# A two-layer block on one core: GpSimd's split of the weights in one instruction per slot, and another place for two steps in VectorE's order

## The chip, the cores and the metric

The kernel runs on one core of one Trainium2 chip. The metric is the time of one execution on the device in microseconds. The core has five engines with programs of their own: TensorE (PE; PEld is its loading of weights), VectorE (DVE), ScalarE (ACT), GpSimd (POOL) and SyncE (SP). They meet only through semaphores. Each engine runs its own instructions in the order of its program.

## The reference

A sequence of 512 tokens with 1024 features goes through two blocks in float32.

- Block 1: RMS norm, one input projection, then two branches. The first is attention with 12 heads of 64 in three dilated windows. The second is a state-space mixer in 8 groups: a causal convolution of 4 taps and a SiLU over x (two chunks of 128 features per group), B and C; a chunked scan with decays; the gate `y = (scan + d_skip * x) * silu(z)`; an RMS norm of y over the 256 features of a group; and an output projection. The branches are gated, added, projected and added to the input. A feed-forward layer of 4096 hidden features with squared ReLU follows.
- Block 2: RMS norm, a projection into a gated convolution of 31 taps and a retention with 4 heads, an output projection, a gated feed-forward layer of 2816 hidden features, and a last gated projection with a second input.

For one group g the norm that is moved by the change is

```python
yg = y.reshape(b, s, SSM_GROUPS, SSM_INNER // SSM_GROUPS)
yg = yg * lax.rsqrt(jnp.mean(yg * yg, axis=-1, keepdims=True) + RMS_EPS)
y = yg.reshape(b, s, SSM_INNER) * norm_w.astype(jnp.float32)
```

## The kernel before

Activations lie with features on the partitions and the 512 tokens along the row. All weights come as one stream of slots: a slot is eight tiles of 128x128, 128x1024 numbers in all, and `RING = 4` slots lie in SBUF at a time. Each projection is done with three matmuls per tile, since a number is split into a high half (rounded for TensorE) and the rest: `w_hi * u_hi`, `w_hi * u_lo`, `w_lo * u_hi` (`exact`, lines 340 to 342). A unit is one slot's eight tiles, 24 matmuls of 512 columns.

A slot passes through four engines. SP loads it into `raw` once `lo_done` says that the slot's former content is used (line 299). ACT rounds it to `w_hi` (`split`, line 785) and counts `hi_done`. GpSimd waits for that, subtracts, `w_lo = raw - w_hi` (line 314, in two halves of 512 columns), and counts `lo_done`. TensorE waits for `lo_done` before it uses the slot. ACT makes the split of a slot when the matmuls that used its place in the ring are over, several units ahead of its use.

In the state-space part the order of all engines is written out by hand, group by group. For group g TensorE runs (`ssm_group`): the transposes of x and B and the product of B and C; `y_spread(g-1)`, which puts the norm factors of group g-1 into bank 6; job x0 of group g+1 (`between(0)`); the state sums; job x1 of group g+1 (`between(1)`); then the heads of group g in two pairs. Pair 0 writes bank 6, and so waits for `y_normed` of group g-1:

```python
for pair in range(2):
    heads = (2 * pair, 2 * pair + 1)
    if g and pair == 0:
        pe.wait_ge(sem("y_normed"), g * 2)
```

Pair 1 writes bank 7. Behind pair 0 comes job B, behind pair 1 job C, and then the two jobs of z. In groups 0 and 1 an attention output `ap` of six tiles follows each of the first four jobs. Jobs alternate between banks 0 and 1 in the order of the stream. So in groups 0 and 1 x0 and x1 of the next group share a bank, with `ap` in the other; from group 2 on x0 and x1 have different banks. In group 7 the jobs between are gate projections.

VectorE's steps per group: `group_inputs` (reads the transposes), `z_silu`, `y_norm(g-1)` (two instructions of 128x512, line 1677: `y_g` times weight times bank 6), `kernels` (products for the heads), `states_on` (the running state, eight short instructions, behind ACT's `first_state`), `conv4` (three taps of 128x512 that read the job's bank and then free it with `out_free`; the first tap is ACT's, line 898), `silu` (line 1533, behind ACT's tanh of line 907; it reads two SBUF tiles), `y_gate`, `y_sum`, `y_factors`. ACT's steps lie between in an order of their own; in groups 0 and 1 it evicts `ap` (line 843) before it goes on, and the tanh for `silu(g+1, 0)` comes after the eviction of the second `ap`.

In block 2 VectorE does the 31 taps of the convolution (line 1862, two SBUF tiles in) and the products of the retention, while the stream of slots goes on.

Of the kernel before, what the change touches and what calls it, by code (L numbers as in the profile page):

```python
# [7 lines left out]
F32 = mybir.dt.float32  # L8
F32R = mybir.dt.float32r
ALU = mybir.AluOpType  # L10
ACT = mybir.ActivationFunctionType

P = 128
# [5 lines left out]
RING = 4  # L19
TILES = 8  # L20
# [18 lines left out]
def group_jobs(g):  # L39
    return [(part, g) for part in ("x0", "x1", "B", "C", "z0", "z1")]  # L40
# [90 lines left out]
def block_program(nc, weights, x, p, vectors, constants, att_tables, ret_tables, acs_dram, out):  # L131
# [3 lines left out]
    def place(name, shape, dt=F32, at=None):  # L135

        size = 4 * int(np.prod(shape[1:]))
        offset = top[0] if at is None else at
        if at is None:
            top[0] += (size + 31) // 32 * 32  # L140
        return nc.alloc_sbuf_tensor_at(name, shape, dt, offset=offset)


    raw = place("raw", [P, RING, TILES * P])
    w_hi = place("w_hi", [P, RING, TILES * P], F32R)
    w_lo = place("w_lo", [P, RING, TILES * P], F32R)
# [94 lines left out]
    def sem(name):  # L241
        if name not in sems:
            sems[name] = nc.alloc_semaphore(name)
        return sems[name]
# [3 lines left out]
    hi_done, lo_done, slot_inside = sem("hi_done"), sem("lo_done"), sem("slot_ended_inside_output")  # L248
# [8 lines left out]
    def v(name, k=0, n=1):  # L257
        return vec[:, VEC[name] + k:VEC[name] + k + n]
# [23 lines left out]
    with block:  # L282


        @block.sync
        def _(sp):
            for c in range(0, C8, 2):
                sp.dma_start(xs[:, c:c + 2, :], x[:, c:c + 2, :]).then_inc(x_landed[c // 2], 16)
            sp.dma_start(vec[:], vectors).then_inc(sem("const_landed"), 16)
            sp.dma_start(cst[:], constants).then_inc(sem("const_landed"), 16)  # L290
            stream = weights[0:SLOTS // RING * RING].rearrange("(g r) p n -> g r p n", r=RING)
            for s in range(RING):
                sp.dma_start(raw[:, s, :], stream[0, s]).then_inc(landed[s], 16)
            sp.dma_start(dist[:], att_tables).then_inc(sem("dist_landed"), 16)
            with sp.Fori(1, SLOTS // RING) as g:
                for s in range(RING):

                    sp.wait_ge(lo_done, g * RING + (s + 1 - RING))
                    sp.dma_start(raw[:, s, :], stream[g, s]).then_inc(landed[s], 16)
            for u in range(SLOTS // RING * RING, SLOTS):  # L300
                sp.wait_ge(lo_done, u + 1 - RING)
                sp.dma_start(raw[:, u % RING, :], weights[u]).then_inc(landed[u % RING], 16)
            for c in range(C8):
                sp.wait_ge(sem("odd_result_ready" if c % 2 else "result_ready"), c // 2 + 1)
                sp.dma_start(out[:, c, :], xs[:, c, :]).then_inc(sem("stored"), 16)
            sp.wait_ge(sem("stored"), 16 * C8)


        @block.gpsimd
        def _(pool):  # L310

            def low_half(slot, n):
                w = slice(n * TILES * P // 2, (n + 1) * TILES * P // 2)
                return nc.gpsimd.tensor_tensor(w_lo[:, slot, w], raw[:, slot, w], w_hi[:, slot, w].bitcast(F32),  # L314
                                               ALU.subtract)

            with pool.Fori(0, SLOTS // RING) as g:
                for s in range(RING):
                    pool.wait_ge(hi_done, g * RING + (s + 1))
                    low_half(s, 0)  # L320
                    low_half(s, 1).then_inc(lo_done, 1)
            for u in range(SLOTS // RING * RING, SLOTS):
                pool.wait_ge(hi_done, u + 1)
                low_half(u % RING, 0)
                low_half(u % RING, 1).then_inc(lo_done, 1)

            for c in range(1, C8, 2):
                pool.wait_ge(sem("y_scaled"), 4 * C8 + c + 1)
                nc.gpsimd.tensor_tensor(xs[:, c, :], xs[:, c, :], pj[:, c, :], ALU.add)\
                    .then_inc(sem("odd_result_ready"), 1)  # L330
# [975 lines left out]
        def _(dve):  # L1306
# [223 lines left out]
            def silu(g, j):  # L1530
                dve.wait_ge(sem("tanh_done"), g * 4 + j + 1)
                now = 4 * (g % 2) + j
                stt(out=post[:, now, :], in0=th[:, j % 2, :], scalar=1.0, in1=post[:, now, :],
                    op0=ALU.add, op1=ALU.mult).then_inc(sem("silu_done"), 1)

            def conv4(g, j):

                job, now = JOBS[group_jobs(g)[j]], 4 * (g % 2) + j
                at = VEC["conv4"] + (4 * g + j) * (CONV4 + 1)
                dve.wait_ge(sem("first_tap"), g * 4 + j + 1)  # L1540
                for back in range(1, CONV4):
                    tap = at + CONV4 - 1 - back
                    if back > 1:
                        dve.drain()
                    last = stt(out=post[:, now, back:T], in0=ps[job.bank][:, 0:T - back], scalar=vec[:, tap:tap + 1],  # L1545
                               in1=post[:, now, back:T], op0=ALU.mult, op1=ALU.add)
                last.then_inc(out_free[job.bank], 1)
                dve.drain()
                nc.vector.memset(tiny[:, 61:62], 0.0).then_inc(sem("conv4_done"), 1)
# [11 lines left out]
            for step in range(QB * PAIRS):  # L1561
                i, s = divmod(step, QB)
# [61 lines left out]
            def kernels(g, heads):  # L1624
                for h in heads:
                    dve.wait_ge(sem("decay_exp"), g * 4 + h + 1)
                    tt(decay[:, h, :], decay[:, h, :], gm[:].rearrange("p c t -> p (c t)"), ALU.mult)\
                        .then_inc(sem("kernel_ready"), 1)
                    dve.wait_ge(sem("bc_exp"), g * 4 + h + 1)
                    tt(bc[:, h, :], bc[:, h, :], post[:, 4 * (g % 2) + 3, :], ALU.mult).then_inc(sem("c_decayed"), 1)  # L1630
# [14 lines left out]
            def y_gate(g, j):  # L1645

                dve.wait_ge(sem("y_done"), 2 * g + j + 1)
                skip = half[:, 16 + 2 * g + j:17 + 2 * g + j]
                stt(out=y_g[:, j, :], in0=post[:, 4 * (g % 2) + j, :], scalar=skip, in1=ps[6 + j][:],
                    op0=ALU.mult, op1=ALU.add)  # L1650
                dve.drain()
                tt(y_g[:, j, :], y_g[:, j, :], zz[:, 2 * (g % 2) + j, :], ALU.mult).then_inc(sem("y_gated"), 1)

            def y_sum(g):
                dve.wait_ge(sem("y_squared"), 2 * g + 2)
                tt(diag[:], sq[:, 0, :], sq[:, 1, :], ALU.add).then_inc(sem("ssm_squares"), 1)
# [17 lines left out]
            def y_norm(g):  # L1674
                dve.wait_ge(sem("ssm_rb"), g + 1)
                for j in range(2):
                    stt(out=y[:, 2 * g + j, :], in0=y_g[:, j, :], scalar=v("ssm_norm", 2 * g + j), in1=ps[6][:],
                        op0=ALU.mult, op1=ALU.mult).then_inc(sem("y_normed"), 1)

            for g in range(GROUPS - 1):  # L1680
                group_inputs(g)
                if g:
                    z_silu(g, 1)
                if g:
                    y_norm(g - 1)
                kernels(g, (0, 1))
                if g < 2:
                    conv4(g + 1, 0)
                states_on(g)
                if g >= 2:  # L1690
                    conv4(g + 1, 0)
                kernels(g, (2, 3))
                conv4(g + 1, 1)
                silu(g + 1, 0)
                y_gate(g, 0)
                conv4(g + 1, 2)
                silu(g + 1, 1)
                y_gate(g, 1)
                y_sum(g)
                conv4(g + 1, 3)  # L1700
                silu(g + 1, 2)
                z_silu(g + 1, 0)
                y_factors(g)
                silu(g + 1, 3)

            def gate_att(c):
                dve.wait_ge(out_free[JOBS["ga", c].bank], JOBS["ga", c].m + 2)
                stt(out=att_acc[:, c, :], in0=th[:, c % 2, :], scalar=1.0, in1=att_acc[:, c, :], op0=ALU.add,
                    op1=ALU.mult).then_inc(sem("att_gated"), 1)
# [7 lines left out]
            g = GROUPS - 1  # L1717
            group_inputs(g)
            z_silu(g, 1)
            y_norm(g - 1)  # L1720
            kernels(g, (0, 1))
            states_on(g)
            gate_att(0)
            kernels(g, (2, 3))
            gate_att(1)
            y_gate(g, 0)
            y_rest(0, 4)
# [466 lines left out]
```

## Time and profile before

| | |
|---|---|
| median of 3 runs | 1925.76 us (1922.82 to 1926.98) |
| the profiled execution | 1922.82 us, its span 1920.9 us |
| mean granted TensorE clock | 0.985 of full speed |
| GpSimd's 578 halves | 766.6 us busy, 1347 ns each on average |

The span is the time from the first to the last instruction in the profile; the execution's own time has the start and the end of the program around it. The page of the profile has the busy time of each engine, 40 slices of the span, the DMA queues, the chain of work that ended last and the costliest groups of instructions. Busy time says little by itself. What counts is whether an engine that leads a stage is made to wait, and for whom.

### The profile page before, as it was taken

Reading aid. Unit: us, or ns where it says so; the run is one execution under the profiler, and the core shown is the slowest. Engines: PE = TensorE matmul, PEld = TensorE weight load, DVE = VectorE, ACT = ScalarE, POOL = GpSimd, SP = SyncE. Lnnn points to the kernel's source line nnn. Section 1 sums busy time; section 2 is a strip of 40 time slices with the busy share of each in tenths; the row PEclk is TensorE's granted clock in tenths of the full one; section 3 lists DMA queues with packets and bytes.
Section 4 is the critical chain, followed back from the end, with each engine's and each line's share of the span. In section 5 each row is a group of like instructions: output and inputs, shape, how many; then the busy total and the mean of one; then the engine's idle time right before and its main releaser. Section 6 shows DMA issues by size and latency. Waiting matters only on the chain.

```text
span 1920.9 us, 24210 instructions
## 1 busy us (share of the span) xinstructions
PE 1824.6 (95%) x8390; PEld 1434.5 (75%) x8390; DVE 870.9 (45%) x1677; ACT 749.2 (39%) x1204; POOL 773.4 (40%) x586
## 2 busy tenths in 40 slices
PE   6999999999999999899999999978888999999987
PEld 4777788888888887588888885755465888888865
DVE  5545554777764112521111228999736333320043
ACT  4444555655564222432222333222234333332242
POOL 3323344333334554244444442533131544544532
PEclk9999999999999999999999999989989999999998
DMA  5222243333324232233223331212011333333321
GB/s 175 77 79 60 73 121 110 99 99 98 105 85 139 91 99 88 88 110 92 99 95 98 97 96 48 88 44 66 22 56 44 101 98 98 94 103 104 105 66 44
DMA packets 46639, 170.49 MB, mean 89 GB/s; under 512 B 5184, under 2 KB 5312, under 8 KB 46304
## 3 DMA queue, kind: packets, MB, share of 16 engines
q1 hardware_dynamic: 43776, 156.77, 26.1%
q10 hardware_dynamic: 2784, 12.65, 1.9%
q8 instruction: 52, 0.85, 0.2%
q14 instruction: 27, 0.22, 0.0%
HBM read 167.24 MB, written 2.16 MB: 88 GB/s over the span
## 4 chain that ended last, share of the span: by engine, by line
PE 82%; DVE 12%; issue 3%; DVEq 1%; ACT 1%; DMA 0%; SPq 0%; POOLq 0%; POOL 0%; ACTq 0%
PE bank L340 25%; PE bank L342 24%; PE bank L341 24%; DVE cv_odd L1862 2%; DVE cv L1862 2%; DVE xs L1402 1%; PE bank L451 1%; PE bank L596 1%; DVE diag L1360 1%; PE bank L460 1%; PE bank L473 1%; PE bank L378 1%; DVE y_u L1405 1%; PE bank L388 1%; PE bank L600 1%
## 5 line engine op out<-in xcount | busy, mean ns | idle before, releaser
L314 POOL TENSOR_TENSOR w_lo<-raw,w_hi 128x512 fp32r<-128x512 f32 x578 | 766.6, 1347 | 1116.1 <-ACT w_hi L785 1115.9
L340 PE MATMUL bank<-u_hi,w_hi 128*128 128x512 f32 x1528 | 612.1, 401 | 12.2 <-DVE glu L1838 4.3
L342 PE MATMUL bank<-u_hi,w_lo 128*128 128x512 f32 x1528 | 596.4, 390 | 0.0
L341 PE MATMUL bank<-u_lo,w_hi 128*128 128x512 f32 x1528 | 595.9, 390 | 0.0
L785 ACT ACTIVATE w_hi<-raw 128x1024 fp32r<-128x1024 f32 x289 | 304.1, 1053 | 252.3 <-PE bank L342 249.9
L340 PEld LDWEIGHTS bank<-u_hi,w_hi 128*128 128x128 f32 x1528 | 287.8, 188 | 80.8 <-issue 18.0
L342 PEld LDWEIGHTS bank<-u_hi,w_lo 128*128 128x128 f32 x1528 | 287.5, 188 | 61.7
L341 PEld LDWEIGHTS bank<-u_lo,w_hi 128*128 128x128 f32 x1528 | 288.0, 189 | 60.7 <-issue 3.3
L340 PE MATMUL bank<-v_hi,w_hi 128*128 128x512 f32 x320 | 126.7, 396 | 0.6 <-ACT y_u L824 0.6
L342 PE MATMUL bank<-v_hi,w_lo 128*128 128x512 f32 x320 | 125.7, 393 | 0.0
L341 PE MATMUL bank<-v_lo,w_hi 128*128 128x512 f32 x320 | 124.7, 390 | 0.0
L1330 DVE TENSOR_TENSOR diag<-diag,sq 128x512 f32<-128x512 f32 x36 | 24.8, 690 | 144.3 <-ACT sq L802 143.5
L1819 DVE TENSOR_TENSOR ffn_acc<-ffn_acc,bank 128x512 f32<-128x512 f32 x32 | 22.1, 689 | 142.5 <-PE bank L342 142.5
L1545 DVE SCALAR_TENSOR_TENSOR post<-bank,vec,post 128x511 f32<-128x511 f32 (+2 forms) x96 | 71.8, 748 | 27.8 <-ACT post L898 22.5
L1811 DVE SCALAR_TENSOR_TENSOR tmp<-bank,tmp 128x512 f32<-128x512 f32 x32 | 22.1, 691 | 136.2 <-ACT tmp L1144 136.2
L342 PEld LDWEIGHTS bank<-v_hi,w_lo 128*128 128x128 f32 x320 | 60.1, 188 | 14.1
L341 PEld LDWEIGHTS bank<-v_lo,w_hi 128*128 128x128 f32 x320 | 60.1, 188 | 13.7 <-issue 0.2
L340 PEld LDWEIGHTS bank<-v_hi,w_hi 128*128 128x128 f32 x320 | 60.2, 188 | 13.5 <-issue 1.2
L340 PE MATMUL bank<-h_hi,w_hi 128*128 128x512 f32 x176 | 69.4, 394 | 0.0
L342 PE MATMUL bank<-h_hi,w_lo 128*128 128x512 f32 x176 | 69.0, 392 | 0.0
L341 PE MATMUL bank<-h_lo,w_hi 128*128 128x512 f32 x176 | 68.3, 388 | 0.0
L898 ACT ACTIVATE post<-bank,vec 128x512 f32<-128x512 f32 x32 | 24.9, 778 | 95.5 <-PE bank L342 94.8
(274 smaller groups left out, 2258.5 us busy)
## 6 DMA issues: line engine op xcount, KB each, us to landing
raw<-weights SPq DMA_DIRECT2D x289, 512.0 KB, 3.6
bc<-acs ACTq DMA_DIRECT2D x16, 512.0 KB, 3.8
xs<-x SPq DMA_DIRECT2D x4, 512.0 KB, 5.2
xs<-x ACTq DMA_DIRECT2D x1, 2048.0 KB, 8.0
out<-xs SPq DMA_DIRECT2D x8, 256.0 KB, 2.0
rt<-ret_tables ACTq DMA_DIRECT2D x1, 1536.0 KB, 6.1
dist<-att_tables SPq DMA_DIRECT2D x1, 512.0 KB, 10.5
p_raw<-p ACTq DMA_DIRECT2D x1, 512.0 KB, 7.0
```

The costliest lines, as they stand in the source:

```text
L314: return nc.gpsimd.tensor_tensor(w_lo[:, slot, w], raw[:, slot, w], w_hi[:, slot, w].bitcast(F32), ALU.subtract)
L340: mm(dst, w_hi[:, slot, w], hi, start=first, stop=False)
L341: mm(dst, w_hi[:, slot, w], lo, start=False, stop=False)
L342: return mm(dst, w_lo[:, slot, w], hi, start=False, stop=last)
L378: mm(ps[4][:], ones, cst[:, 0:T], start=True, stop=True)
L785: af(w_hi[:, slot, :], raw[:, slot, :], ACT.Copy).then_inc(hi_done, 1)
L898: af(post[:, 4 * (g % 2) + j, :], ps[job.bank][:], ACT.Identity, scale=vec[:, at + CONV4 - 1:at + CONV4], bias=vec[:, at + CONV4:at + CONV ...
L1330: tt(diag[:], diag[:], sq[:, c % 2, :], ALU.add).then_inc(sq_used, 1)
L1545: last = stt(out=post[:, now, back:T], in0=ps[job.bank][:, 0:T - back], scalar=vec[:, tap:tap + 1], in1=post[:, now, back:T], op0=ALU.mult ...
L1811: stt(out=tmp[:, j % 2, :], in0=ps[j % 2][:], scalar=0.0, in1=tmp[:, j % 2, :], op0=ALU.max, op1=ALU.mult).then_inc(out_free[j % 2], 1)
L1819: tt(ffn_acc[:, j, :], ffn_acc[:, j, :], ps[j % 2][:], ALU.add).then_inc(out_free[j % 2], 1)
L1862: return stt(out=acc, in0=cat31[:, i, t:t + T], scalar=w, in1=acc, op0=ALU.mult, op1=ALU.add)
```

## The change

The halves of `low_half` become one instruction of 128x1024 per slot. In groups 0 and 1 `conv4(g+1, 0)` moves behind `states_on(g)`, where it already stood for the later groups. `y_norm(g-1)` moves from before `kernels(g, (0, 1))` to behind `silu(g+1, 0)`, and in group 7 to behind `kernels(g, (2, 3))`.

```diff
         def _(pool):
-
-            def low_half(slot, n):
-                w = slice(n * TILES * P // 2, (n + 1) * TILES * P // 2)
-                return nc.gpsimd.tensor_tensor(w_lo[:, slot, w], raw[:, slot, w], w_hi[:, slot, w].bitcast(F32),
-                                               ALU.subtract)
-
             with pool.Fori(0, SLOTS // RING) as g:
                 for s in range(RING):
                     pool.wait_ge(hi_done, g * RING + (s + 1))
-                    low_half(s, 0)
-                    low_half(s, 1).then_inc(lo_done, 1)
+                    nc.gpsimd.tensor_tensor(w_lo[:, s, :], raw[:, s, :], w_hi[:, s, :].bitcast(F32),
+                                            ALU.subtract).then_inc(lo_done, 1)
             for u in range(SLOTS // RING * RING, SLOTS):
                 pool.wait_ge(hi_done, u + 1)
-                low_half(u % RING, 0)
-                low_half(u % RING, 1).then_inc(lo_done, 1)
+                nc.gpsimd.tensor_tensor(w_lo[:, u % RING, :], raw[:, u % RING, :], w_hi[:, u % RING, :].bitcast(F32),
+                                        ALU.subtract).then_inc(lo_done, 1)
...
                 if g:
                     z_silu(g, 1)
-                if g:
-                    y_norm(g - 1)
                 kernels(g, (0, 1))
-                if g < 2:
-                    conv4(g + 1, 0)
                 states_on(g)
-                if g >= 2:
-                    conv4(g + 1, 0)
+                conv4(g + 1, 0)
                 kernels(g, (2, 3))
                 conv4(g + 1, 1)
                 silu(g + 1, 0)
+                if g:
+                    y_norm(g - 1)
                 y_gate(g, 0)
...
             z_silu(g, 1)
-            y_norm(g - 1)
             kernels(g, (0, 1))
             states_on(g)
             gate_att(0)
             kernels(g, (2, 3))
+            y_norm(g - 1)
             gate_att(1)
             y_gate(g, 0)
```

## Rows read from the trace of the kernel before

**Rows 1.** The page, busy us, share of the span and instructions of TensorE.

```profile
PE 1824.6 (95%) x8390; PEld 1434.5 (75%) x8390; DVE 870.9 (45%) x1677; ACT 749.2 (39%) x1204; POOL 773.4 (40%) x586
```

**Rows 2.** Windows: length, busy us (count) of PE, PEld, DVE, ACT, POOL; PE's clock; DMA.

```profile
225.00:616.00 391.00, 391.00 (x2176) 325.68 (x2175) 255.92 (x449) 221.96 (x401) 157.70 (x120) 1.00 0.34 105
1189.00:1370.00 181.00, 156.75 (x613) 115.51 (x611) 167.79 (x244) 46.87 (x63) 72.35 (x44) 0.95 0.22 67
```

**Rows 3.** Who TensorE waited for: us in total, times, longest.

```profile
PE bank L388 <- DVE diag L1360: 15.5, 8, 7.4
...
PE bank L699 <- DVE rot_k L1917: 9.4, 3, 7.5
...
PE bank L728 <- DVE diag L1968: 4.4, 1, 4.4
```

**Rows 4.** Time line of GpSimd and VectorE in block 2's convolution: start, us, instruction.

```profile
1215.67 6.48 POOL L314 TENSOR_TENSOR w_lo<-raw,w_hi 128x512 fp32r<-128x512 f32 x4 [7.49 <-ACT w_hi L785]
...
1211.31 0.74 DVE L1862 SCALAR_TENSOR_TENSOR cv<-cat,vec,cv 128x512 f32<-128x512 f32 x1
...
1217.53 1.77 DVE L1862 SCALAR_TENSOR_TENSOR cv_odd<-cat,vec,cv_odd 128x512 f32<-128x512 f32 x1
1219.23 1.78 DVE L1862 SCALAR_TENSOR_TENSOR cv<-cat,vec,cv 128x512 f32<-128x512 f32 x1
```

**Rows 5.** Time lines of groups 0 (235 and 237 us) and 1.

```profile
235.91 0.58 PE L340 MATMUL bank<-u_hi,w_hi 128*128 128x512 f32 x1
...
236.99 1.78 DVE L1640 SCALAR_TENSOR_TENSOR states<-states,tiny,bank 128x64 f32<-128x64 f32 x8 [2.72 <-ACT states L1006]
...
294.31 0.58 PE L340 MATMUL bank<-u_hi,w_hi 128*128 128x512 f32 x1
...
295.39 1.78 DVE L1640 SCALAR_TENSOR_TENSOR states<-states,tiny,bank 128x64 f32<-128x64 f32 x8 [2.74 <-ACT states L1006]
...
300.97 2.40 DVE L1545 SCALAR_TENSOR_TENSOR post<-bank,vec,post 128x511 f32<-128x511 f32 x3 [1.04 <-ACT post L898]
...
306.39 1.36 DVE L1533 SCALAR_TENSOR_TENSOR post<-th,post 128x512 f32<-128x512 f32 x1 [2.84 <-ACT th L907]
...
295.02 2.55 POOL L314 TENSOR_TENSOR w_lo<-raw,w_hi 128x512 fp32r<-128x512 f32 x2 [1.42 <-ACT w_hi L785]
...
305.91 2.99 POOL L314 TENSOR_TENSOR w_lo<-raw,w_hi 128x512 fp32r<-128x512 f32 x2 [1.42 <-ACT w_hi L785]
...
304.19 0.66 PE L596 MATMUL bank<-decay,xd 128*64 128x128 f32 x8
```

**Rows 6.** Time line of group 3; L1677 is y_norm(2), L596 pair 0.

```profile
385.20 1.40 DVE L1677 SCALAR_TENSOR_TENSOR y<-y_g,vec,bank 128x512 f32<-128x512 f32 x2
...
391.65 1.78 DVE L1640 SCALAR_TENSOR_TENSOR states<-states,tiny,bank 128x64 f32<-128x64 f32 x8 [2.64 <-ACT states L1006]
...
400.79 0.69 DVE L1533 SCALAR_TENSOR_TENSOR post<-th,post 128x512 f32<-128x512 f32 x1
...
396.14 0.66 PE L596 MATMUL bank<-decay,xd 128*64 128x128 f32 x8
```

**Rows 7.** Time line of group 7: the last of kernels(2, 3), and pair 0.

```profile
563.33 0.68 DVE L1630 TENSOR_TENSOR bc<-bc,post 128x512 f32<-128x512 f32 x1
...
563.44 0.66 PE L596 MATMUL bank<-decay,xd 128*64 128x128 f32 x8
```

**Rows 8.** Windows behind TensorE's long waits, columns as in rows 2.

```profile
1259.90:1268.00 8.10, 7.05 (x14) 4.21 (x15) 7.31 (x10) 1.54 (x2) 4.21 (x3) 0.51 0.42 129
1374.50:1378.00 3.50, 3.50 (x4) 1.51 (x5) 0.00 (x0) 0.00 (x0) 0.00 (x0) 0.50 0.00 0
1378.00:1384.00 6.00, 6.00 (x18) 3.25 (x17) 4.54 (x8) 1.27 (x3) 0.00 (x0) 0.79 0.00 0
1400.50:1404.00 3.50, 3.45 (x4) 1.51 (x5) 3.40 (x6) 3.04 (x6) 0.00 (x0) 0.50 0.01 2
1404.00:1407.00 3.00, 3.00 (x10) 1.74 (x9) 2.73 (x5) 0.63 (x1) 0.00 (x0) 0.94 0.00 0
```

## The prediction

> **What bounds the kernel now.** I read the page's first part first: TensorE is busy for 95% of the span [rows 1]. The question for every edit is therefore whether TensorE must wait. Next came busy time by stage, for the two stages that the edits touch. In the state-space stage (225 to 616 us, all eight groups) TensorE is busy for 391.00 of 391.00 us at full clock: no gap is there that a new wait could use up. In the convolution and retention stage (1189 to 1370 us) it is busy for 156.75 of 181.00 us and VectorE for 167.79, so there VectorE leads [rows 2]. The table of TensorE's waits names what it pays elsewhere; the longest single ones are 7.5, 7.4 and 4.4 us [rows 3]. The time line of a group then shows the order in which the edited work must come.
>
> **Edit 1, one GpSimd instruction per slot in place of two.** No row shows TensorE waiting for `w_lo`: ACT prepares the weights three or four slots ahead. So GpSimd's own time is hidden, and would cost only if it rose to the 5.6 us that a unit of eight tiles takes (in group 1 TensorE needs 9.9 us, 294.31 to 304.19, for fourteen); two 512-column halves take 2.55 us, or 2.99 with a VectorE operation let in between [rows 5], so the pair merged should take no more.
>
> What isn't hidden is what GpSimd does to VectorE. Four GpSimd instructions from 1215.67 take 6.48 us, 1.62 each. Of the VectorE taps beside them, which read two SBUF tiles, two take 1.77 and 1.78 us and start 1.70 apart; the same tap takes 0.74 with GpSimd idle, with the same overlap of 0.08 some 0.66 apart. That is 1.04 us lost per GpSimd instruction, 2.1 per slot [rows 4]. That VectorE waits for the end of the instruction, and isn't just slowed, is seen in group 1: the silu that starts at 306.39, beside a GpSimd pair that began at 305.91, ends at 307.75, which is 0.56 us after the first half is done (1.28 us, half of the 2.55 of the undisturbed pair at 295.02 [rows 5]). With one instruction of 2.55 us a blocked tap takes 1.77 + 1.27, but one tap is blocked per slot and not two: 2.3 us lost in place of 2.1. That is +0.2 us a slot. 44 instructions are 22 slots in the stage that VectorE leads [rows 2], so +5 us. Bounds: where only one half of a slot hit a tap before, the whole 1.27 us is added, 28 us for 22 slots; if half a microsecond of fixed cost goes with the second instruction, the block is shorter and the stage gains 6. I take +5, since taps there run back to back, as in [rows 4].
>
> The Trainium skill (SBUF — State Buffer, Who interferes with whom) says that a VectorE instruction with two SBUF inputs and a GpSimd instruction that reads SBUF exclude each other for a whole instruction; the 0.56 us behind the first half agrees with it. Its GPSIMD Engine Reference (Performance versus the Vector engine) gives 4497 ns for 2048 columns of a two-input operation; with 1.27 us for 512 an estimate for 1024 is 2.35 us, and by it this term would be about nothing instead of +5.
>
> **Edit 2, conv4(g+1, 0) behind states_on(g) for g = 0 and 1.** `conv4` ends by freeing the bank of x0. In groups 0 and 1 an attention output follows each job, so x1 is written into that same bank, and TensorE waits on `out_free` before it. (From group 2 on the order already was this one, and x1 uses the other bank.) In group 1 TensorE starts x1 at 294.31; `states_on(1)` starts at 295.39, having waited 2.74 us for ACT's state copy, and takes 1.78; conv4's three instructions, 2.40 us, then start at 297.09 (each overlaps its neighbour by 0.08) and end at 299.49; with 0.06 us from VectorE's end to TensorE's start, x1 starts at 299.55. That is 5.2 us late. Group 0 has the same figures: x1 at 235.91, states at 236.99, conv4 over at 241.09, x1 at 241.15, so again 5.2 [rows 5]. Nothing covers it: TensorE's only work before x1 is the state sums, already counted. ACT is behind the late conv4 only with `tanh_conv(g+1, 0)`, which comes after x1 and one attention output. Term: 10.4 us.
>
> **Edit 3, y_norm(g-1) from the start of a group to behind silu(g+1, 0).** `y_norm` is two instructions; it reads bank 6, and TensorE may write bank 6 (pair 0 of the heads) only when both are done. Before, it ran at 385.20 in group 3, 11 us ahead of pair 0 at 396.14. Now conv4(g+1, 0), kernels(2, 3), conv4(g+1, 1) and the silu stand ahead of it. Taking it out early gains nothing, since VectorE then idles 2.64 us before `states_on` anyway (391.65); everything from there to the silu stays where it is. The silu starts at 400.79 and with 0.69 us, less the overlap, leaves VectorE at 401.40; there y_norm takes 1.40 us, as at 385.20, to 402.80, and pair 0 starts at 402.85 instead of 396.14: 6.7 us [rows 6]. Queued behind that wait in TensorE's order are pair 0, job B, pair 1 and the rest of the group; VectorE's y_gate and ACT's y_square need pair 0 and move with it. y_gate(g, 0) formerly had to wait for VectorE's kernels and conv4 behind pair 0 and now finds them done, so nothing further is late. Groups 2 to 6 are alike: 5 x 6.7 = 33.5 us.
>
> Group 1 has one attention output more between x1 and pair 0, but it doesn't cover the wait: ACT evicts that output before the tanh of the silu. On the old clock, in which pair 0 starts at 304.19, the silu starts at 306.39, released by that tanh. It is blocked by GpSimd's slot from 305.91; merged, that is over at 308.46, the silu 0.56 later at 309.0, y_norm at 310.4: 6.3 us, of which 1.3 come from edit 1 [rows 5]. Edit 2's shift of the whole group changes none of these differences. Group 7: kernels(2, 3) end with 0.68 us from 563.33 and leave VectorE at 563.93, y_norm is over at 565.33 and pair 0 starts at 565.4 instead of 563.44, 2.0 us [rows 7]. Group 0 has no y_norm. Term: 33.5 + 6.3 + 2.0 = 41.8 us.
>
> **What the stalls do to TensorE's clock.** Eight of these stalls are over 5 us, in a stage that ran at clock 1.00. After a wait of 7.5 us the granted clock was 0.51, that is the 1.2 GHz level, over 8.1 us; after 7.4 us it was 0.50 for 3.5 us and then 0.94 of 3 us; after 4.4 us it was 0.50 for 3.5 us and 0.79 of the next 6 [rows 8, 3]. Half of such a stretch is lost: 4.0, 1.9 and 3.0 us. Ends: nothing, and 4.0 a stall. The work behind a stall here is dense, as in the 1.9 case, with short matmuls ahead of it; I take 2.2. Eight times that is 17.6 us. The 2.0 us stall gets none.
>
> **Sum.** 10.4 + 41.8 + 17.6 + 5 = 74.8 us. The profiled execution took 1922.8 us (its span 1920.9), so 1997.6; the median of the runs is 2.9 above that execution, so the forecast is 2000 us.
>
> **Rivals.** (a) The stalls don't lower the clock, or the lost clock lies on work that would have waited: 17.6 less, 1983. For it: none of the three rows is from this stage. Against: three waits of this length, three falls. (b) GpSimd's longer hold is the large part: +28 instead of +5, 2023. For it: the rotated keys and the first scores in retention have TensorE behind them. Against: tap behind tap gives a difference of 0.2 a slot only. (c) Not slower: the moved work costs nothing because the two waits are met before TensorE comes to them, or because it gets the time back from waits later on, 1926 plus or minus edit 1's few. It would decide from where the stalls come to under 4 us altogether. Against: in 391 us there is no idle time to give back, and each late start above follows from the order of VectorE's program, in which no instruction can overtake. (d) The change of order delays less than it seems: the stalls of groups 2 to 6 are there but shorter, because conv4 and the silu come forward by the 1.3 us that y_norm left. It would be five times 1.3 less, 1992 with less clock lost too; it falls with the 2.64 us of idle time.
>
> **How the numbers follow.** The forecast has 0.70 (with (d)'s small cut inside it), its own range 1988 to 2012: two thirds of the clock term either way. (a) has 0.13, (b) 0.12, (c) 0.03, and 0.02 is for what I haven't seen. The range of 1968 to 2026 takes in (a) with a GpSimd gain of 6 and some shorter stalls, and (b); from the median, 1925.8 + 52.2 for the waits - 6 - 4 = 1968, and 1925.8 + 52.2 + 17.6 + 28 = 2024, with 2 more for a longer stall. A measurement of this kernel tells 0.2% (4 us) from no change. Slower by over 0.2%: 0.97; within: 0.02; faster: 0.01, for an edit 1 that gains more than it seems with (c).
>
> **What would show it.** TensorE's table of waits, now empty between 225 and 616 us, would show some 5.2 us before x1 in groups 0 and 1 on a `post` of conv4, and 6.7 us before pair 0 in groups 2 to 6 on `y`, 6.3 in group 1 and 2.0 in group 7. From group 2 on, a group's period rises by about 9 us. The granted clock is near 0.5 for some 4 us after each. There would be 289 GpSimd instructions of 128x1024, of 2.3 to 2.6 us, and taps of 2.5 to 3.1 us in place of pairs of 1.7. I am wrong if pair 0 starts with less than 5 us of wait, if the clock stays at 1.00, or if the stage from 1189 us grows by over 10 us or shrinks.

## The result, and the profile after

The changed kernel takes 1997.03 us (median of 4 runs, 1996.33 to 1999.91) against 1924.95 (4 runs, 1922.82 to 1926.98) for the kernel before: a ratio of 1.0373, 95% interval 1.0361 to 1.0386, 72.1 us more. The profiled execution took 1996.41 us, its span is 1994.5 us.

The page of the changed kernel, busy us, share of the span and instructions, and GpSimd's group (busy us and mean ns of one), which answer to [rows 1]:

```profile
PE 1840.8 (92%) x8390; PEld 1446.5 (73%) x8390; DVE 886.9 (44%) x1677; ACT 749.0 (38%) x1204; POOL 716.9 (36%) x297
...
L314 POOL TENSOR_TENSOR w_lo<-raw,w_hi 128x1024 fp32r<-128x1024 f32 x288 | 707.7, 2458 | 1243.9 <-ACT w_hi L779 1243.8
```

TensorE does the same 8390 matmuls, and its share falls from 95 to 92%: it stands still more. Who it waits for in the state-space stage of the changed kernel (220 to 690 us; in total, times, longest), where the kernel before has one wait of 2.0 us on a silu at 224 us, just ahead of group 0:

```profile
PE bank L590 <- DVE y L1671: 41.3, 7, 7.0
PE bank L334 <- DVE post L1539: 9.9, 2, 5.0
PE bank L565 <- DVE post L1527: 1.9, 1, 1.9
```

L590 is pair 0 and L1671 is y_norm; L334 is a projection's first matmul, here x1's, and L1539 is conv4. The single waits, from TensorE's time line (start, us, instruction, wait ahead of it): x1 in groups 0 and 1, then pair 0 in groups 1, 2, 4 and 7.

```profile
243.91 0.76 PE L334 MATMUL bank<-u_hi,w_hi 128*128 128x512 f32 x1 [4.97 <-DVE post L1539]
...
310.09 0.76 PE L334 MATMUL bank<-u_hi,w_hi 128*128 128x512 f32 x1 [4.97 <-DVE post L1539]
...
327.76 1.12 PE L590 MATMUL bank<-decay,xd 128*64 128x128 f32 x8 [5.92 <-DVE y L1671]
...
386.25 1.12 PE L590 MATMUL bank<-decay,xd 128*64 128x128 f32 x8 [6.67 <-DVE y L1671]
...
487.14 1.12 PE L590 MATMUL bank<-decay,xd 128*64 128x128 f32 x8 [7.03 <-DVE y L1671]
...
634.83 0.66 PE L590 MATMUL bank<-decay,xd 128*64 128x128 f32 x8 [1.72 <-DVE y L1671]
```

VectorE's own time line shows why in group 2: conv4, the silu and y_norm follow each other without a gap, y_norm ends at 386.20, and pair 0 starts at 386.25.

```profile
382.49 1.57 DVE L1539 SCALAR_TENSOR_TENSOR post<-bank,vec,post 128x510 f32<-128x510 f32 x2
...
384.19 0.69 DVE L1527 SCALAR_TENSOR_TENSOR post<-th,post 128x512 f32<-128x512 f32 x1
384.80 1.40 DVE L1671 SCALAR_TENSOR_TENSOR y<-y_g,vec,bank 128x512 f32<-128x512 f32 x2
```

The stalls are one part of the loss; what they leave behind is the other. Windows of the changed kernel (columns as in [rows 2]): the whole stage, the stretches behind the stalls of x1 in group 0 and of pair 0 in groups 1, 2 and 5, the one behind group 7's short wait, and the convolution's stage:

```profile
225.00:687.00 462.00, 410.44 (x2178) 341.13 (x2179) 259.30 (x451) 221.92 (x401) 143.92 (x60) 0.94 0.28 89
243.00:249.00 6.00, 5.09 (x12) 4.06 (x13) 3.25 (x6) 0.00 (x0) 0.00 (x0) 0.50 0.23 79
327.00:335.00 8.00, 7.24 (x45) 6.26 (x46) 2.15 (x4) 0.63 (x1) 0.00 (x0) 0.74 0.42 130
386.00:393.00 7.00, 6.75 (x44) 5.87 (x45) 1.64 (x3) 0.63 (x1) 0.00 (x0) 0.77 0.33 129
537.00:544.00 7.00, 6.18 (x37) 5.30 (x38) 2.21 (x4) 0.63 (x1) 0.00 (x0) 0.58 0.42 143
634.00:641.00 7.00, 6.17 (x48) 5.23 (x49) 5.26 (x9) 2.86 (x5) 2.77 (x1) 1.00 0.22 75
1260.00:1441.00 181.00, 153.22 (x615) 112.63 (x614) 167.37 (x244) 47.01 (x62) 63.38 (x23) 0.97 0.22 67
```

Of the 73.6 us between the two profiled executions, 71.4 had come by the last pair of group 7, which starts at 642.18 us and not at 570.80. Of these, 3.0 lie ahead of the first new stall: without it x1 of group 0 would start at 238.94, and before it did at 235.91. So the new stalls and what they leave behind are 68.4 us. The rest of the program added 2.2.

### The profile page after: what moved, and what is told of

It reads as the page before. It is cut to its first block, busy times and chain, and to the rows that moved or that the text cites. A ratio compares the mean times of both kernels' runs of the same rounds, so it can differ in the third digit from the quotient of the medians.

```text
span 1994.5 us, 23921 instructions
## 1 busy us (share of the span) xinstructions
PE 1840.8 (92%) x8390; PEld 1446.5 (73%) x8390; DVE 886.9 (44%) x1677; ACT 749.0 (38%) x1204; POOL 716.9 (36%) x297
## 4 chain that ended last, share of the span: by engine, by line
PE 78%; DVE 15%; issue 3%; ACT 2%; DVEq 2%; DMA 0%; SPq 0%; POOLq 0%; POOL 0%; ACTq 0%
PE bank L334 24%; PE bank L336 23%; PE bank L335 23%; DVE cv_odd L1853 2%; DVE cv L1853 2%; DVE post L1539 1%; DVE xs L1396 1%; PE bank L590 1%; PE bank L445 1%; PE bank L454 1%; PE bank L594 1%; PE bank L467 1%; DVE diag L1354 1%; PE bank L382 1%; DVE y_u L1399 1%
## 5 line engine op out<-in xcount | busy, mean ns | idle before, releaser
L314 POOL TENSOR_TENSOR w_lo<-raw,w_hi 128x1024 fp32r<-128x1024 f32 x288 | 707.7, 2458 | 1243.9 <-ACT w_hi L779 1243.8
L334 PE MATMUL bank<-u_hi,w_hi 128*128 128x512 f32 x1528 | 615.8, 403 | 24.5 <-DVE post L1539 9.9
L334 PEld LDWEIGHTS bank<-u_hi,w_hi 128*128 128x128 f32 x1528 | 289.9, 190 | 95.9 <-issue 31.7
L334 PE MATMUL bank<-v_hi,w_hi 128*128 128x512 f32 x320 | 126.5, 395 | 0.6 <-ACT y_u L818 0.6
L1539 DVE SCALAR_TENSOR_TENSOR post<-bank,vec,post 128x511 f32<-128x511 f32 (+2 forms) x96 | 71.8, 748 | 56.5 <-ACT post L892 51.4
L335 PEld LDWEIGHTS bank<-v_lo,w_hi 128*128 128x128 f32 x320 | 60.1, 188 | 13.6 <-issue 0.2
L334 PEld LDWEIGHTS bank<-v_hi,w_hi 128*128 128x128 f32 x320 | 60.2, 188 | 13.2 <-issue 1.2
L334 PE MATMUL bank<-h_hi,w_hi 128*128 128x512 f32 x176 | 69.3, 394 | 0.0
L335 PE MATMUL bank<-h_lo,w_hi 128*128 128x512 f32 x176 | 68.3, 388 | 0.0
```

The source lines that it names most:

```text
L314: nc.gpsimd.tensor_tensor(w_lo[:, s, :], raw[:, s, :], w_hi[:, s, :].bitcast(F32), ALU.subtract).then_inc(lo_done, 1)
L334: mm(dst, w_hi[:, slot, w], hi, start=first, stop=False)
L335: mm(dst, w_hi[:, slot, w], lo, start=False, stop=False)
```

## The experiments

The kernel before was run beside each: 1924.82, 1925.05, 1925.03 and 1925.08 us in the four groups of runs. "Over before" is the difference to the one of its own group.

### Each edit alone

GpSimd's merge alone:

```diff
-                    low_half(s, 0)
-                    low_half(s, 1).then_inc(lo_done, 1)
+                    nc.gpsimd.tensor_tensor(w_lo[:, s, :], raw[:, s, :], w_hi[:, s, :].bitcast(F32),
+                                            ALU.subtract).then_inc(lo_done, 1)
```

> The kernel before with edit 1 alone: one GpSimd instruction of 1024 columns per slot. Theory (the longer hold of a port that GpSimd and VectorE share costs VectorE a little where it leads): 3 to 6 us more, with no new wait of TensorE between 225 and 616 us. Rival (the hold is the large part of the 72 us, through tanh, silu and TensorE's clock): 15 to 30 us more. Second rival (one instruction's fixed cost saved makes up for the longer hold): within 1 us of the kernel before.

Measured: 1927.07 us (11 runs), ratio 1.0015 (1.0006 to 1.0024), 2.3 over before. That is less than the 3 to 6 us of the theory and more than the 1 us of the second rival. The large rival (15 to 30 us) is out.

`conv4(g + 1, 0)` behind `states_on(g)` in groups 0 and 1 alone:

```diff
-                if g < 2:
-                    conv4(g + 1, 0)
                 states_on(g)
-                if g >= 2:
-                    conv4(g + 1, 0)
+                conv4(g + 1, 0)
```

> The kernel before with edit 2 alone: conv4(g+1, 0) behind states_on(g) in groups 0 and 1. Theory: two waits of 5.0 us before x1 and a fall of the granted clock behind each worth 2 to 3 us, together 14 to 16 us more. Rival (the clock behind a wait costs nothing): 10 us more. Rival (the time is got back from later waits): under 4 us.

Measured: 1939.25 us, ratio 1.0077 (1.0063 to 1.0090), 14.4 over before; its waits on conv4 are 9.9 us in two.

`y_norm(g - 1)` in its late place alone:

```diff
-                if g:
-                    y_norm(g - 1)
                 kernels(g, (0, 1))
...
                 silu(g + 1, 0)
+                if g:
+                    y_norm(g - 1)
```

> The kernel before with edit 3 alone: y_norm(g-1) behind silu(g+1, 0), in group 7 behind kernels(2, 3). Theory: five waits of 6.7 us in groups 2 to 6, one of 4.6 to 5.0 in group 1 (shorter than in the changed kernel by the half GpSimd instruction that the silu no longer waits for), one of 1.7 to 2.0 in group 7, in all 40 us, and six falls of the clock at 1.5 to 2.5 us each, 12 us: 50 to 54 us more. Rival (no cost through the clock): 40. The three edits alone should add up to the whole 72 us within 3 us if they don't act on each other.

Measured: 1978.93 us, ratio 1.0279 (1.0265 to 1.0293), 54.1 over before, with 40.4 us of waits on y:

```profile
PE bank L595 <- DVE y L1676: 40.4, 7, 7.0
```

The three make 70.8, the whole change 72.1: the parts nearly add up, and y_norm's place is three quarters of it. One place where they act on each other can be seen: the wait of group 1 is 4.84 us here and 5.92 in the whole change, since the silu ahead of y_norm meets the longer GpSimd instruction there.

### Is the clock's share real: the stalls filled with matmuls

The changed kernel, with matmuls into a free bank that nobody reads while TensorE would stand still. They add nothing to what the program computes.

```diff
+                if g < 2:
+                    keep_clock(5)
                 between(1)
 
                 for pair in range(2):
                     heads = (2 * pair, 2 * pair + 1)
+                    if pair == 0 and 0 < g < GROUPS - 1:
+                        keep_clock(7)
                     if g and pair == 0:
                         pe.wait_ge(sem("y_normed"), g * 2)
```

> The changed kernel with TensorE kept busy in the new waits: seven dummy matmul calls into the free bank 4 ahead of the wait for y_normed in groups 1 to 6, five ahead of x1 in groups 0 and 1. They fill 6.0 of 6.7 and 4.3 of 5.0 us. Theory (the lost clock is a cost of its own beside the wait): the clock stays at 1.00 there and the kernel is 15 to 18 us faster than the changed kernel, 54 to 58 us over the kernel before. Rival (the waits alone are the cost, the slow stretches lie on work that would have waited): no faster than the changed kernel, 70 to 74 us over the kernel before.

Measured: 1979.39 us, ratio 1.0281 (1.0267 to 1.0295), 17.6 faster than the changed kernel (1997.03) and 54.6 over before. Its waits and the clock of its stage:

```profile
PE bank L594 <- DVE y L1675: 5.4, 6, 1.7
...
PE bank L334 <- DVE post L1543: 1.4, 2, 0.7
```

```profile
220.00:690.00 470.00, 461.42 (x2392) 365.57 (x2388) 264.96 (x456) 229.50 (x411) 155.98 (x65) 1.00 0.29 92
```

The conv4 and the y_norm are as late as without this edit, so the late work is still paid: from pair 0 of group 2 to that of group 3 there are now 48.55 us, which is the 41.83 of the kernel before and 6.7 more. In the changed kernel they are 49.99. What comes back is the lost clock. The whole change is 54.6 us of late work and 17.6 of clock.

### Is it the wait on bank 6: norm factors in a bank of their own

y_norm late as in the changed kernel (GpSimd and conv4 as before), but `y_spread` writes bank 5, and stands behind x0, where VectorE and ACT are done with that bank. The product of B and C, which writes it next, waits for y_norm instead, a whole group later. Pair 0 then waits for no y_norm.

```diff
-                    last = mm(ps[6][:, t * P:(t + 1) * P], tiny[:, 40 + t:41 + t].broadcast_to([P, P]), ident,
+                    last = mm(ps[5][:, t * P:(t + 1) * P], tiny[:, 40 + t:41 + t].broadcast_to([P, P]), ident,
...
-                    if g and pair == 0:
-                        pe.wait_ge(sem("y_normed"), g * 2)
```

> Edit 3 alone with the norm factors of y in bank 5 instead of bank 6, put there after job x0, so that pair 0 needs no word from y_norm; the late place in VectorE's order is kept. Theory (the price of the late y_norm is paid only through the bank that pair 0 needs): within 3 us of the kernel before, against 54 us more with bank 6, and no wait between 225 and 616 us but the 2 us one at the start. Rival (VectorE's later order costs by itself, through y_gate, the squares and what ACT does next): 15 us or more over the kernel before.

Measured: 1927.67 us (11 runs), ratio 1.0019 (1.0009 to 1.0029), 2.6 over before, where the same late y_norm with bank 6 costs 54.1. No wait on y is left:

```profile
PE bank L572 <- DVE post L1534: 4.3, 6, 2.0
```

So nearly all of the loss isn't VectorE's order as such, but the bank that pair 0 and the late reader share. The expectation missed in one point, since it had no new wait at all: five short ones on the silu of the second chunk have come, 2.3 us in all, besides the 2.0 us one. This order isn't quite free.

### How it grows with y_norm's place

From the kernel before, with y_norm one step and two steps less late than in the change:

```diff
                 if g >= 2:
                     conv4(g + 1, 0)
+                if g:
+                    y_norm(g - 1)
                 kernels(g, (2, 3))
```

> The kernel before with y_norm(g-1) moved in groups 1 to 6 only to behind conv4(g+1, 0), ahead of kernels(2, 3). Theory (the wait is the end of y_norm in VectorE's order less the start of pair 0): nothing in group 1, 1.1 us in each of groups 2 to 6, 5.6 us, and at most 4 more through the clock: 5 to 10 us more. Rival (VectorE is idle for 2.6 us ahead of states_on, so a later y_norm only fills idle time): within 1 us.

> The kernel before with y_norm(g-1) moved in groups 1 to 6 only to behind kernels(2, 3), ahead of conv4(g+1, 1). Theory: nothing in group 1 (y_norm over 3 us before pair 0), 3.5 us in each of groups 2 to 6, 17.6 us; the clock falls behind waits of this length at least partly, 5 to 10 us more: 22 to 28 us more. Rival (a wait of 3.5 us leaves the clock alone, as the 3 us one in retention nearly does): 17 to 18 us more.

Measured: behind conv4 1938.64 us, ratio 1.0072 (1.0058 to 1.0085), 13.6 over before; behind `kernels(2, 3)` 1951.55 us, ratio 1.0137 (1.0120 to 1.0155), 26.5 over before. The second came as expected, with 18.0 us of waits in five and four falls of the clock. The first missed. Its waits in the stage are

```profile
PE bank L571 <- DVE post L1533: 8.9, 6, 2.0
...
PE bank L596 <- DVE y L1677: 6.0, 5, 1.5
```

The 6.0 us on y are what the order gives (5.6 worked out). The others are new: five more waits, 6.9 us in all, of the product of B and C (L571) for the silu of the second chunk, which the kernel before waits for only once, 2.0 us. VectorE's time line in group 3 shows where its chain got late:

```profile
400.79 1.41 DVE L1677 SCALAR_TENSOR_TENSOR y<-y_g,vec,bank 128x512 f32<-128x512 f32 x2
402.11 0.68 DVE L1627 TENSOR_TENSOR decay<-decay,gm 128x512 f32<-128x512 f32 x1
402.71 0.68 DVE L1630 TENSOR_TENSOR bc<-bc,post 128x512 f32<-128x512 f32 x1
403.31 1.77 DVE L1627 TENSOR_TENSOR decay<-decay,gm 128x512 f32<-128x512 f32 x1
405.01 1.78 DVE L1630 TENSOR_TENSOR bc<-bc,post 128x512 f32<-128x512 f32 x1
```

y_norm puts `kernels(2, 3)` 1.3 us later, and two of its instructions then meet a slot's GpSimd instructions and take 1.77 and 1.78 us in place of 0.68. In the kernel before, the second `conv4` of the group lies beside that slot, and its three taps, which read a bank and one SBUF tile, aren't held:

```profile
398.05 2.72 POOL L314 TENSOR_TENSOR w_lo<-raw,w_hi 128x512 fp32r<-128x512 f32 x2 [4.23 <-ACT w_hi L785]
398.28 2.39 DVE L1545 SCALAR_TENSOR_TENSOR post<-bank,vec,post 128x511 f32<-128x511 f32 x3
```

y_gate comes 3.5 us later by it (1.3 and twice 1.1), and the silu that follows through the square and ACT's decays and tanh 3.1 us. TensorE is itself held 1.1 us by y_norm in group 3, the silu formerly ended 0.5 us ahead of its use (423.36 for 423.86 in group 4), and the rest, some 1.4 us, is the new wait, five times over. This was a reading of the trace; the test of it came with the quarters, below.

### How long a GpSimd instruction should be

The kernel before with GpSimd's subtraction in four instructions of 256 columns per slot (and, in the same way, eight of 128 and sixteen of 64):

```diff
-                w = slice(n * TILES * P // 2, (n + 1) * TILES * P // 2)
+                w = slice(n * TILES * P // 4, (n + 1) * TILES * P // 4)
...
-                    low_half(s, 0)
-                    low_half(s, 1).then_inc(lo_done, 1)
+                    for n in range(3):
+                        low_half(s, n)
+                    low_half(s, 3).then_inc(lo_done, 1)
```

> The kernel before with four GpSimd instructions of 256 columns per slot. Theory (VectorE is shut out until the running GpSimd instruction ends, so the wait of a lone two-input operation goes with the instruction's length, while back-to-back taps lose about the same): the wait of TensorE for the rotated keys shrinks from 7.5 to about 7, a blocked tap takes about 1.2 us instead of 1.77, and the time is 0 to 4 us less. Rival (more instructions, each with its fixed cost and its turn of the port, hold VectorE longer per slot): 2 to 8 us more.

> The kernel before with GpSimd's subtraction in eight instructions of 128x128 per slot (four, of 128x256, gave 1916.7, two 1925.0, one 1927.1). Theory: VectorE pays for the length of the GpSimd instruction that it meets, and TensorE collects that where VectorE leads. The undisturbed instructions of 1024 and 512 columns take 2.40 and 1.27 us, so 128 columns should take about 0.42 us, and a tap that meets one 1.1 us in place of 1.2. A slot then has eight of them, 3.4 us alone and up to 8 us when each lets a tap in between; a slot is used every 8.2 us there. So I expect 1913 to 1919, close to the quarters. Rival: the work of eight short instructions makes GpSimd the one that the stream of slots waits for; then waits of TensorE on w_lo appear and the time is over 1922.

> The kernel before with sixteen GpSimd instructions of 128x64 per slot. Eight per slot gave 1905.4; there, beside dense taps of VectorE, 38 of them took 31.38 us, 0.83 each, so a slot took 6.6 us where TensorE uses one every 8.2 at the most and every 5.6 when it is not held up, and TensorE once waited 1.1 us for w_lo. Theory: the two engines take turns, so a GpSimd instruction costs about as long as the tap that it lets in plus its own work; 64 columns should take 0.65 to 0.8 us beside taps and 0.28 alone, 10 to 13 us per slot beside taps. GpSimd then is what the stream of slots waits for in the convolution: waits of TensorE on w_lo of 15 us or more in the stage of the taps, and 1910 to 1935 us, slower than eighths. Rival: shorter blocks go on paying and GpSimd keeps up: under 1904.

Measured, with the whole slot from the merge alone:

| per slot | columns | median us | over before | ratio, 95% | slot alone, us | GpSimd busy, us |
|---|---|---|---|---|---|---|
| 1 | 1024 | 1927.07 | +2.3 | 1.0006 to 1.0024 | 2.40 | 707.8 |
| 2 (before) | 512 | 1925.05 | | | 2.55 | 766.6 |
| 4 | 256 | 1916.74 | -8.3 | 0.9942 to 0.9970 | 2.83 | 878.8 |
| 8 | 128 | 1905.43 | -19.6 | 0.9884 to 0.9913 | 3.40 | 1095.3 |
| 16 | 64 | 1917.10 | -8.0 | 0.9936 to 0.9969 | 4.53 | 1478.0 |

I had put the quarters at nothing to 4 us and the eighths at 1913 to 1919: both gains were larger. The eighths beat both kernels. In their trace VectorE's instructions in the convolution no longer meet long blocks, they take turns with GpSimd's: 38 of those in 31.38 us, 0.83 each, and taps of 0.95.

```profile
1204.09 31.38 POOL L314 TENSOR_TENSOR w_lo<-raw,w_hi 128x128 fp32r<-128x128 f32 x38
```

```profile
1205.90 0.95 DVE L1864 SCALAR_TENSOR_TENSOR cv<-cat,vec,cv 128x512 f32<-128x512 f32 x1
```

From the first product of the convolution's gate to the first rotated keys the two kernels compare so (before, then eighths; columns as in [rows 2]):

```profile
1186.96:1257.46 70.50, 61.14 (x266) 49.02 (x264) 68.48 (x75) 17.22 (x23) 33.21 (x21) 1.00 0.26 83
```

```profile
1182.17:1243.79 61.62, 60.54 (x266) 49.13 (x265) 59.54 (x75) 17.83 (x24) 61.50 (x78) 1.00 0.26 82
```

The same 75 VectorE instructions take 8.9 us less, and VectorE led there: the stretch is 8.9 us shorter, until TensorE and GpSimd are as full (60.54 and 61.50 of 61.62). Only 3.6 us of it come from the 50 taps (47.7 us, then 44.1). The four first taps, which multiply one SBUF tile by a value per partition, give 3.3 (before, then eighths), and the products for `cat` and `rt` 1.6 each:

```profile
L1859 DVE TENSOR_SCALAR cv<-cat,vec 128x512 f32<-128x512 f32 x4 | 5.6, 1434 | 0.2
```

```profile
L1861 DVE TENSOR_SCALAR cv<-cat,vec 128x512 f32<-128x512 f32 x4 | 2.3, 614 | 0.2
```

My expectations for quarters and eighths had weighed only the taps and the rotated keys, and so were too small. A further 6.4 us come in retention, where the waits for the rotated keys fall from 9.4 us [rows 3] to 3.6 and the clock in the stretch to the last scores is 0.97, not 0.90; about 1 us is lost again by the end of the program; and 4.4 lie before 224 us, 3.4 of them in one place, the first norm, where four short instructions of VectorE stand beside GpSimd (before, then eighths):

```profile
16.70 4.80 DVE L1360 TENSOR_SCALAR diag<-cst,tiny 128x128 f32<-128x128 f32 x4
```

```profile
16.75 1.57 DVE L1362 TENSOR_SCALAR diag<-cst,tiny 128x128 f32<-128x128 f32 x4
```

The sixteenths came out as the theory said in time, slower than the eighths, but with 12.2 us of waits on `w_lo` in all where I had asked for 15 in one stage: GpSimd runs without a pause there (149 instructions in 70.95 us, 0.48 each), and TensorE waits for it.

```profile
PE bank L342 <- POOL w_lo L314: 12.2, 7, 3.2
```

Quarters also tell whether the missed 6.9 us of the y_norm behind conv4 were the block:

> y_norm behind conv4(g+1, 0), as in the experiment that cost 13.6 us (5.6 had been worked out from the order alone), now with quarters on GpSimd. In that run TensorE waited 8.9 us in six places for the silu of the second chunk. Theory: these are not the order but the lock: y_norm puts kernels(2, 3) 1.3 us later, there two of its instructions meet a GpSimd slot and take 1.76 and 1.77 us instead of 0.69, and what hangs behind (y_gate, the squares, ACT's next tanh, the silu) comes 1.4 us late. Quarters shorten each meeting by half: the waits for the silu fall from 8.9 to under 4 us, and the cost over quarters alone (1916.7) is 7 to 10 us: 1924 to 1927. Rival: the chain is late by its order whatever GpSimd does; then the waits stay near 8.9 us and the time is 1930 (13.6 more).

Measured: 1924.60 us (11 runs), ratio to before 1.0003 (0.9994 to 1.0012), 7.9 over quarters alone. The two instructions take 1.22 us each in place of 1.77, the five waits for the silu fall from 6.9 to 2.0 us, and the 6.0 us on y stay. So most of the part that the order had not explained was the block of VectorE (13.6 us over before, 7.9 over quarters), and the order gave the rest.

### The change's order with short GpSimd instructions

The changed kernel (edits 2 and 3) with quarters in place of edit 1.

> The changed order of VectorE (edits 2 and 3) with GpSimd's subtraction in four instructions per slot. Theory: edits 2 and 3 cost what they cost whatever GpSimd does, since their stalls follow from the order of the program, and the quarters' gain lies in another stage. The changed kernel is 69.9 over the one with edit 1 alone (1997.0 against 1927.1), less 1.3 for group 1, so 1916.7 + 68.6 = 1985, between 1982 and 1989. Rival: quarters make VectorE's late steps so much earlier that the stalls shrink: each silu beside a GpSimd instruction is over 1 us sooner in eight groups, 8 us less, under 1979.

Measured: 1986.62 us, ratio 1.0318 (1.0303 to 1.0332), 69.9 over quarters alone, as the changed kernel is 70.0 over the merge alone. The waits on conv4 are 9.9 us in two, as in the changed kernel, and those on y 40.3 in seven, 1.0 less. The gain of shorter instructions and the loss by the order leave each other nearly alone.

## Why the prediction was right, and where it was off

**What bounds the kernel.** TensorE, which in the state-space stage had no gap; [rows 2] held. Every stall there went into the end: 51.2 us of waits and 17.1 of clock, as the trace shows it, are 68.3 of the 68.4 us that came from the first stall to the end of the stage, and none was got back behind it.

**Edit 2** was sized 10.4 us of waits; the trace has 4.97 twice, 9.9. With its two falls of the clock the edit alone costs 14.4.

**Edit 3** was sized 41.8 us: 6.7 in groups 2 to 6, 6.3 in group 1 and 2.0 in group 7. The trace has 6.67 four times and 7.03 once, 5.92 and 1.72, in all 41.3. Of the extra 1.3 us that edit 1 was to bring into group 1, 1.1 are there: with the merge, the silu beside a slot takes 2.42 us instead of 1.36, and the wait is 5.92 us and not the 4.84 of edit 3 alone. VectorE's idle time before `states_on` grew by what y_norm left, 2.73 to 4.05 us in group 2, as the prediction said. From one pair 0 to the next, groups 2 to 6, it takes 8.2 to 9.1 us more, where the last step, to group 7, takes 4.2.

**The clock** was sized 17.6 us: eight falls of 2.2. Filling the stalls gave back 17.6. In the trace the single falls cost 1.4 to 2.8 us, 17.1 in all: the heads' two pairs start 7.36 us apart before (403.50 - 396.14) and 8.79 after group 2's stall (395.04 - 386.25), 9.82 after group 6's; the most is behind x1 of group 0, where the way to the next stall (243.91 to 305.12) takes 61.21 us for 58.40. That the term was met exactly is partly luck, since 2.2 was chosen between 1.9 and 4.0. Group 7's 1.72 us cost no clock, as assumed. "Near 0.5 for some 4 us after each" holds roughly: the windows behind the stalls give 3 to 6 us.

**Edit 1** is the term that was off: +5 expected, +2.3 measured. The mechanism is right: one long block in place of two short ones, blocked instructions of up to 2.88 us, 289 instructions, of 2.40 us where undisturbed (an estimate from the figure in the Trainium skill's GPSIMD Engine Reference, Performance versus the Vector engine, was 2.35). But the difference per slot is a tenth of a microsecond, not two: from the first gate to the first rotated keys the merge adds 1.1 us in its 21 halves, 71.55 for 70.50, since the one long instruction is 0.15 us shorter than two halves, which I left at nothing. In retention it adds nothing: the waits for the rotated keys are 3.6 us longer in all (13.0 for 9.4), but those on the first scores (`r_s`) fall from 6.3 us to 0.2. The kernel before, then the merge alone:

```profile
PE bank L699 <- DVE r_s L1924: 6.3, 3, 2.6
```

```profile
PE bank L694 <- DVE rot_k L1912: 13.0, 3, 9.0
PE bank L694 <- DVE r_s L1919: 0.2, 1, 0.2
```

**The sum.** 51.2 us of waits (52.2 forecast), 17.6 of clock (17.6), 2.3 of GpSimd (5): 71.1, against 72.1 measured and 74.8 forecast. The forecast was 2.7 us high by edit 1 and 1.0 by the waits; nothing large cancelled. Against the profiled execution the forecast was 1997.6 for 1996.41; the 2.9 us put on top for the median were 0.6 here.

**The rivals.** (a), no clock cost, fell with the filled stalls; it would have been 17.6 less. (b), +28 from GpSimd's long hold, fell with the merge alone, +2.3. (c), absorbed, fell: y_norm may be late for little (+2.6), but only with a bank of its own. (d), shorter stalls, fell: 6.67 where 5.4 would have been seen.

**What I had not weighed** is the other direction of edit 1. The argument of alternating blocks says that a shorter instruction pays as well, and it is worth more than edit 1 by far, -19.6 us. The rows that gave +0.2 us a slot for the merge would have told the direction, but not the size: in the convolution over half of the gain comes from other instructions than the rows of taps, and so do the 3.4 us of the first norm.

## What to carry to other kernels

Before a step is moved on one engine, find the bank or buffer that it frees and who writes it next: y_norm had 9.5 us of slack to the writer (386.60 to 396.14), the new place ends 16.2 us later, and the loss was the difference plus 2.2 us of slow clock for each stall; with another bank for the late reader it cost 2.6 us in all. Where VectorE leads and GpSimd works beside it, the length of GpSimd's instruction is a size to tune, down to where GpSimd itself gets late, here below 128 columns. And a step moved within its slack can still cost, if its neighbours then meet another engine's block.

## What the runs showed of the hardware

- A tap of VectorE with two SBUF tiles that meets a GpSimd instruction waits for its end: the longest take 2.88 us for 1024 columns, 1.78 for 512, 1.23 for 256, 0.96 for 128 and 0.85 for 64, against 0.74 for a tap alone, each time some 0.5 us more than the GpSimd instruction itself. The Trainium skill (SBUF — State Buffer, Who interferes with whom) describes the exclusion as one for a whole instruction, and all five lengths agree.
- VectorE's instructions that read a bank and one SBUF tile aren't held: in the kernel before, conv4's taps take 0.74 or 0.75 us beside GpSimd as elsewhere.
- A GpSimd subtraction costs 2.40, 1.27, 0.71, 0.43 and 0.28 us for 1024, 512, 256, 128 and 64 columns (slots alone, divided by their instructions): some 0.14 us of it fixed, by the difference of the last two (3.40/8 and 4.53/16).
- It isn't only the taps with two large SBUF inputs that are held: four 128x128 multiplications by a value per partition took 4.80 us beside GpSimd's halves and 1.57 beside eighths.
- Waits of 5 to 7 us let TensorE's granted clock fall to 0.50 (the 1.2 GHz level) each time, at a cost of 1.4 to 2.8 us, those of 3.5 to 3.9 us (y_norm behind `kernels(2, 3)`) cost 1.3 to 1.6 us of it four times and once nothing, the one of 1.7 us nothing. The 2.0 us wait at 224 us did so in some executions and not in others: the window 225 to 230 us has 1.00 in the kernel before and 0.72 with the merge alone, which is 1.5 us between these two traces.
